# The first token group's front placed inside dense attention's second half

### What is the reference?

```python
o_a = dilated_attention(...)                       # 8 heads x 64, from an input projection of RMSNorm(x)
o_b = dense_attention(q_b, k_b, v_b, 192 ** -0.5)  # 4 heads, 4096 x 4096, softmax
mixed = concat([rms_norm(o_a, gout_a), rms_norm(o_b, gout_b)])
x = x + mixed @ w_out                              # 1024 -> 1024
hq = rms_norm(x, norm_mem_q)
p  = softmax((hq @ w_mq) . mk * 128 ** -0.5)       # 4 heads, 256 memory tokens
x = x + (p @ mv) @ w_mo                            # 512 -> 1024
hf = rms_norm(x, norm_ffn)
x = x + (silu(hf @ w_gate) * (hf @ w_up)) @ w_down # 1024 -> 2816 -> 1024
return rms_norm(x, norm_final)
```

### What does the change do?

The first group's front is cut into 27 pieces, each of which takes one of the score slots: five in each query block from 10 to 14 and two in block 15. On TensorE, a piece's work stands ahead of the pair of key tiles it is attached to; its reader on ScalarE or VectorE frees the slot. Square, log and exponential steps of the two norms (the root as exp of -0.5 log) and the norms' products are attached to later key tiles. The second norm's transposes (L955's kind), the copies of their results and the last block's denominators stay behind dense attention. All of w_out is loaded at the start of the second half, its scaling on GpSimd becomes a `tensor_tensor` product with a broadcast gain, and GpSimd also squares the 8 tiles of the mix of groups 0 and 1, which ScalarE did. The loads of both mixes and of the first x move earlier.

```diff
+    FIRST = ([("sums", 0)] + [("o1", j) for j in range(8)] + [("turn", 0), ("turn", 1), ("mq", 0), ("mq", 1)] + [("S6", h) for h in range(4)]
+             + [("PV6", tt) for tt in range(4)] + [("back", 0)] + [("o2", tt) for tt in range(4)] + [("sums", 1)])
+    FIRST_AT = [(q, m) for q in range(10, 16) for m in (4, 6, 9, 11, 14)]
+    FIRST_AT = dict(zip(FIRST_AT[:26] + [(15, 9)], FIRST))
...
+            if kt % 2 == 0 and (q, kt // 2) in FIRST_AT:
+                SLOTS.append(FIRST_AT[q, kt // 2])
             SLOTS.append((q, kt))
...
# SyncE
         for q in range(16):
             if q == 8:
                 e.wait_ge(sem("mkv"), 6)
-            if q >= 8:
-                if q > 8:
-                    e.wait_ge(sem("wog"), q - 8)
-                e.dma_start(out=wof, in_=w_out[:, q - 8, :]).then_inc(sem("wof"), 16)
-            if q == 10:
-                e.wait_ge(sem("obs0"), 80)
-                load_mix(0)
+                e.wait_ge(sem("eA"), 48)
+                e.wait_ge(sem("eD"), 48)
+                for c in range(8):
+                    if c > 0:
+                        e.wait_ge(sem("wog"), c)
+                    e.dma_start(out=wof, in_=w_out[:, c, :]).then_inc(sem("wof"), 16)
                 for tt in range(4):
                     load_x2(0, tt)
                 e.dma_start(out=gmq, in_=bcast_row(g_memq)).then_inc(sem("gmq"), 16)
+                e.dma_start(out=gff0, in_=bcast_row(g_ffn)).then_inc(sem("gmq"), 16)
+            if q == 9:
+                e.wait_ge(sem("obs0"), 80)
+                load_mix(0)
+            if q == 12:
+                e.wait_ge(sem("obs1"), 80)
+                load_mix(1)
             e.wait_ge(sem("ob"), q + 1)
             e.dma_start(out=ob_d[...], in_=obst[q % 2]).then_inc(sem("obs%d" % (q % 2)), 16)
...
# GpSimd
+        for c in range(8):
+            e.wait_ge(sem("wof"), 16 * (c + 1))
+            e.tensor_tensor(out=wo[:, c, :], in0=wof, in1=gc[:, 5 + c:6 + c].broadcast_to([128, D]), op=ALU.mult).then_inc(sem("wog"), 1)
+        for n in range(2):
+            e.wait_ge(sem("mix"), 32 * (n + 1))
+            if n == 1:
+                e.wait_ge(sem("S6"), 4)
+                e.wait_ge(sem("PV6"), 4)
+            for c in range(8):
+                e.tensor_tensor(out=sq0[n][c], in0=mix[:, c, :], in1=mix[:, c, :], op=ALU.mult).then_inc(sem("msq"), 1)
         for J in range(176):
-            if J == 3:
-                for c in range(8):
-                    e.wait_ge(sem("wof"), 16 * (c + 1))
-                    e.tensor_scalar(out=wo[:, c, :], in0=wof, scalar1=gc[:, 5 + c:6 + c], scalar2=None, op0=ALU.mult).then_inc(sem("wog"), 1)
+            if J < 3:
+                e.wait_ge(sem(("mss", "pre", "o2")[J]), (16, 8, 4)[J])
...
# TensorE: one piece in a slot (two kinds of eight shown)
+        def first_front(kind, j):
+            sl = SLOT_OF[kind, j]
+            b = 2 * (sl % 3)
+            slot_free(sl)
+            if kind == "sums":
+                for c in range(8):
+                    e.wait_ge(sem("msq"), 8 * j + c + 1)
+                    for tt in range(4):
+                        col = 2 * tt + c // 4
+                        ins = e.matmul(out=ps[b][:, col:col + 1], lhsT=sq0[j][c][:, tt * 128:(tt + 1) * 128], rhs=ones[:, 0:1], ...)
+                    ins.then_inc(sem("mss"), 1)
+            if kind == "o1":
+                tt, w = j // 2, j % 2
+                if j == 0:
+                    e.wait_ge(sem("wog"), 8)
+                    e.wait_ge(sem("mix"), 32)
+                for half in range(2):
+                    for c in range(4 * w, 4 * w + 4):
+                        ins = e.matmul(out=ps[b + half], lhsT=mix[:, c, tt * 128:(tt + 1) * 128], rhs=wo[:, c, blk512(half)], ...)
+                ins.then_inc(sem("o1"), 1)
...
# TensorE: the order in a query block, and what stays behind dense attention
                 for m in range(16):
+                    if closed(q, m):
+                        S5(q, 2 * m - 1, 2)
                     if q % 8 > 0 and m == 2:
-                        S5(q, 3, 2)
                         D5(q - 1)
+                    if (q, m) in FIRST_AT:
+                        first_front(*FIRST_AT[q, m])
                     pair5(q, m)
...
+        for tt in range(4):
+            e.wait_ge(sem("pre"), 5 + tt)
+            for c in range(8):
+                ins = e.transpose(out=psT[tt][:, c, :], in_=xn2[tt][:, c * 128:(c + 1) * 128], identity=ident)
+            ins.then_inc(sem("ntr"), 1)
+        D5(15)
...
# VectorE: readers of o1, PV6 and o2 ahead of an add of dense attention
+                    if (q, g + 1) in FIRST_AT and FIRST_AT[q, g + 1][0] in (("PV6",), ("o1", "o2"))[t]:
+                        first_front(*FIRST_AT[q, g + 1])
+                    if 32 * q + kt in DVE_STEPS:
+                        first_norms(*DVE_STEPS[32 * q + kt])
+                    e.wait_ge(sem("P5"), P5_AT[q, kt])
...
# ScalarE, VectorE: the last stage starts at group 0
-        for g in range(-1, 8):
+        for g in range(8):
             for k in range(60):
```

More of the change, by code:

```diff
@@ L274, in build @@
     X = [view(98048, [128, 4, D], F32), view(122624, [128, 4, D], F32)]
+    sq0 = [[view(34816 + c * 1024, [128, 512], BF16) for c in range(8)],
+           [view((24576, 38912)[c // 4] + c % 4 * 1024, [128, 512], BF16) for c in range(8)]]
+    hq0 = view(34816, [128, 8, 512], BF16)
+    mqT0 = view(24576, [128, 4, 512], BF16)
+    PT60 = view(34816, [128, 4, 1024], BF16)
+    moT0 = view(34816, [128, 4, 512], BF16)
+    gff0 = view(28672, [128, D], F32)
     th = [view(118528 + i * 2048, [128, 512], F32) for i in range(2)]
@@ L323, in dists_at, with steps_of @@
         return [(b - 2) * 16 + i for i in range(n) if i * NTILE // 16 == k and (b - 2) * 16 + i < len(DISTS)]
+    FIRST = ([("sums", 0)] + [("o1", j) for j in range(8)] + [("turn", 0), ("turn", 1), ("mq", 0), ("mq", 1)] + [("S6", h) for h in range(4)]
+             + [("PV6", tt) for tt in range(4)] + [("back", 0)] + [("o2", tt) for tt in range(4)] + [("sums", 1)])
+    FIRST_AT = [(q, m) for q in range(10, 16) for m in (4, 6, 9, 11, 14)]
+    FIRST_AT = dict(zip(FIRST_AT[:26] + [(15, 9)], FIRST))
+    PAIR_OF = {piece: 16 * q + m for (q, m), piece in FIRST_AT.items()}
+    def steps_of(name, kind, tile, later):
+        return {2 * PAIR_OF[kind, tile(tt)] + later: (name, tt) for tt in range(4)}
+    ACT_STEPS, DVE_STEPS = {}, {}
+    for norm, kind, tile in ((1, "o1", lambda tt: 2 * tt + 1), (2, "o2", lambda tt: tt)):
+        ACT_STEPS.update(steps_of("square%d" % norm, kind, tile, 5))
+        ACT_STEPS.update(steps_of("log%d" % norm, kind, tile, 6))
+        ACT_STEPS.update(steps_of("root%d" % norm, kind, tile, 7))
+        for K, step_ in steps_of("norm%d" % norm, kind, tile, 8).items():
+            while not 2 <= K % 32 < 29:
+                K += 1
+            DVE_STEPS[K] = step_
     SLOTS = []
@@ L335, in build, with emptied, closed @@
     SLOT_OF = {key: i for i, key in enumerate(SLOTS)}
+    P5_AT = {key: sum(k_ not in PAIR_OF for k_ in SLOTS[:i + 1]) for i, key in enumerate(SLOTS)}
+    def emptied(i):
+        kind, j = SLOTS[i]
+        if kind == "sums":
+            return "rtm", 2 * j + 1
+        if kind in ("o1", "S6", "PV6", "o2"):
+            return {"o1": "r1", "S6": "P6", "PV6": "mo", "o2": "r2"}[kind], j + 1
+        if kind in ("turn", "mq", "back"):
+            return {"turn": "hg", "mq": "mqT", "back": "moT"}[kind], 2 * j + 2
+        return "P5", P5_AT[kind, j]
+    def closed(q, m):
+        return (q % 8 > 0 and m == 2) or (q, m) in FIRST_AT
     DVE_KT = 29
@@ L829, in pair5 @@
             S5(q, a, 0)
-            if m > 0 and (m != 2 or q % 8 == 0):
+            if m > 0 and not closed(q, m):
                 S5(q, a - 1, 2)
@@ L847, in pair5 @@
             PV5(*back, 1, 1)
+        def first_front(kind, j):
+            sl = SLOT_OF[kind, j]
+            b = 2 * (sl % 3)
+            slot_free(sl)
+            if kind == "sums":
+                for c in range(8):
+                    e.wait_ge(sem("msq"), 8 * j + c + 1)
+                    for tt in range(4):
+                        col = 2 * tt + c // 4
+                        ins = e.matmul(out=ps[b][:, col:col + 1], lhsT=sq0[j][c][:, tt * 128:(tt + 1) * 128], rhs=ones[:, 0:1],
+                                       start=(c == 0 and tt == 0), stop=(c == 7), skip_group_check=True)
+                    ins.then_inc(sem("mss"), 1)
[6 more added lines that the diff above has]
+                    for c in range(4 * w, 4 * w + 4):
+                        ins = e.matmul(out=ps[b + half], lhsT=mix[:, c, tt * 128:(tt + 1) * 128], rhs=wo[:, c, blk512(half)],
+                                       start=(c % 4 == 0), stop=(c % 4 == 3))
+                ins.then_inc(sem("o1"), 1)
+            if kind == "turn":
+                for i in range(2):
+                    tt = 2 * j + i
+                    e.wait_ge(sem("pre"), tt + 1)
+                    for c in range(8):
```

(158 more changed lines are left out.)

98 lines of the change are left out of this document (56 added, 42 removed).

### Where does the old version spend its time?

How to read it: one execution, slowest core, us unless ns; L and a number is a source line. 1 busy time by engine, 2 the same in 40 slices (tenths; PEclk the granted TensorE clock), 3 DMA queues, 4 the chain that set the end, 5 groups by cost and what they waited for, 6 DMA issues and landing times.

```text
span 2539.1 us, 48901 instructions; the slowest of 8 cores (2534.7 to 2539.1 us)
## 1 busy us (share of the span) xinstructions
PE 2439.0 (96%) x16728; PEld 1205.6 (47%) x16728; DVE 1502.4 (59%) x1845; ACT 1394.1 (55%) x1835; POOL 359.6 (14%) x411
## 2 busy tenths in 40 slices
PE   5999999998999999999968999999999999999998
PEld 2444444444555555555534444444444444444443
DVE  4667655556999987999934444453444534444442
ACT  5355558887999977999833333433334232333321
POOL 0000011110000001534501201111120211202020
PEclk9999999999999999999988999999999999999999
DMA  8755367557444423200052434243342424433251
GB/s 199 209 151 129 100 140 126 119 114 177 68 65 59 72 39 68 85 26 14 26 160 68 129 98 120 78 151 91 116 125 73 152 75 125 133 104 97 67 149 59
DMA packets 144424, 263.73 MB, mean 104 GB/s; under 512 B 60480, under 2 KB 93632, under 8 KB 141888
## 3 DMA queue, kind: packets, MB, share of 16 engines
q1 hardware_dynamic: 110416, 140.52, 20.5%
q0 software_dynamic: 33776, 120.09, 20.2%
HBM read 240.12 MB, written 65.54 MB: 120 GB/s over the span
## 4 chain that ended last, share of the span: by engine, by line
PE 86%; ACT 4%; DMA 3%; DVE 3%; issue 3%; POOL 1%; SPq 0%; ACTq 0%; DVEq 0%; POOLq 0%
PE psum L1057 12%; PE psum L1033 11%; PE psum L1042 11%; PE psum L651 7%; PE psum L811 7%; PE psum L941 5%; PE psum L684 4%; PE psum L774 3%; PE psum L778 3%; PE psum L782 3%; ACT arena L1261 2%; PE psum L689 2%; PE psum L649 2%; PE psum L964 2%; PE psum L1009 2%
## 5 line engine op out<-in xcount | busy, mean ns | idle before, releaser
L1261 ACT ACTIVATE arena<-psum 128x1024 bf16<-128x1024 f32 x512 | 520.7, 1024 | 41.9 <-PE psum L783 17.6
L1611 DVE TENSOR_TENSOR arena<-arena 128x1024 f32<-128x1024 f32 x400 | 456.8, 1216 | 31.7 <-ACT arena L1261 31.7
L811 PE MATMUL psum<-arena 64*128 64x512 bf16 x2016 | 397.6, 376 | 0.0
L1359 ACT ACTIVATE arena<-psum 128x512 f32<-128x512 f32 x176 | 105.0, 596 | 462.0 <-PE psum L1033 461.8
L1033 PE MATMUL psum<-arena 128*128 128x512 bf16 x1408 | 334.3, 380 | 1.2 <-ACT arena L1342 1.2
L1042 PE MATMUL psum<-arena 128*128 128x512 bf16 x1408 | 332.9, 379 | 0.0
L1057 PE MATMUL psum<-arena 128*128 128x512 bf16 x1408 | 315.6, 379 | 0.0
L1705 DVE SCALAR_TENSOR_TENSOR arena<-arena,psum 128x512 f32<-128x512 f32 x176 | 120.9, 687 | 325.2 <-ACT arena L1359 323.2
L651 PE MATMUL psum<-arena 128*128 128x512 bf16 x960 | 216.5, 383 | 3.9 <-ACT arena L1099 3.9
L1281 ACT ACTIVATE arena<-arena 128x1024 bf16<-128x1024 f32 x96 | 101.0, 1052 | 210.5 <-DVE arena L1689 117.8
L1033 PEld LDWEIGHTS psum<-arena 128*128 128x128 bf16 x1408 | 136.5, 98 | 160.1 <-issue 3.2
(11 more groups left out here) (162 smaller groups left out, 3519.0 us busy)
## 6 DMA issues: line engine op xcount, KB each, us to landing
arena<-wg_bf POOLq DMA_DIRECT2D x176, 256.0 KB, 3.0
arena<-wu_bf POOLq DMA_DIRECT2D x176, 256.0 KB, 3.0
arena<-x SPq DMA_DIRECT2D x64, 512.0 KB, 7.6
out<-arena SPq DMA_DIRECT2D x32, 512.0 KB, 3.4
lat_d<-arena SPq DMA_DIRECT2D x8, 1024.0 KB, 8.4
arena<-wd_bf SPq DMA_DIRECT2D x1, 5632.0 KB, 26.2
wg_bf<-w_gate POOLq DMA_DIRECT2D x7, 768.0 KB, 8.2
wu_bf<-w_up POOLq DMA_DIRECT2D x7, 768.0 KB, 8.4
```

The lines of the kernel that those rows point to most:

```text
L811: ins = e.matmul(out=ps[6 + i], lhsT=vtok[rows, kt, i * 128:(i + 1) * 128], rhs=PT5[G % 4][rows, t, i * 512:(i + 1) * 512], start=(kt == 0 ...
L1261: e.activation(out=PT5[G % 4][:, kt % 2, :], in_=psum[:, SLOT_OF[q, kt] % 3 * 1024:SLOT_OF[q, kt] % 3 * 1024 + 1024], func=AF.Exp, scale=S ...
L1611: e.tensor_tensor(out=own, in0=own, in1=P_, op=ALU.add).then_inc(sem("ad"), 1)
```

### How fast was the old version?

| | before |
|---|---|
| time, median of 3 | 2546.2 us (2543.99 to 2546.55) |
| profiled execution's own time | 2540.67 us |
| span of the profile, slowest core | 2539.1 us |
| TensorE busy | 2439.0 us (96%) |
| VectorE busy | 1502.4 us (59%) |
| ScalarE busy | 1394.1 us (55%) |
| GpSimd busy | 359.6 us (14%) |
| exponentials of dense attention, L1261 | 512 x 1024 ns |
| VectorE adds of dense attention, L1611 | 400 x 1216 ns |

### Faster or slower?

New time over old: 1.0025, so close to no change.

The change made the kernel slightly slower: 2551.4 us against 2547.2 us, medians of 17 runs each, ratio 1.0025 with a 95% interval of 1.0015 to 1.0036. The profiled execution took 2550.5 us with spans of 2533.5 to 2547.8 us.

A forecast was written before the change was run, and what follows sets the result against it. It took nearly full engines in dense attention and the lone 89 us front as bounds: 82 us removed, 41 paid for pieces, gain 41, less 15 to 20 us first-piece wait, net about 25; 2520 us, range 2499 to 2556.

The forecast's parts named there:

- 16 of these 30 us: First piece in dense attention's second half: waiting 15 to 20 us for GpSimd and loads, cutting the gain from 41 to 25.
- What bounds the stretch, and what goes away: Behind dense attention: first group's front runs alone for 89 us; about 7 us of transposes and copies stay, 82 go.
- The wait of the first piece: Fourth pair of block 10: first piece waits 15 to 20 us for GpSimd's scalings and squares and the loads in sequence.
- 6 us per scaling beside VectorE: GpSimd in dense attention's second half: new scaling form estimated at about 6 us each, between 2.9 and 17.3 us.
- with VectorE idle: GpSimd's scaling in the kernel before: read as 2.9 us with VectorE idle, 17.3 us beside it.
- GpSimd's load on VectorE: Dense attention's second half: only GpSimd's wait beside VectorE was priced; VectorE's about 29 us of piece work could nearly be held.
- The pieces' price: Dense attention's second half: pieces cost some 39 us on full TensorE, 41 us with a few stalls.
- few stalls at slot hand-overs: Score slots of dense attention's second half: a few stalls raise the pieces' cost from some 39 to 41 us.
- The other side: First piece: scaling as slow as before, TensorE stands some 50 us, then lowered clock, about 2554 us; slower by over 0.2%: 0.20.

### Why was the prediction wrong?

It forecast 2520 us, 27 us faster; the kernel took 2551.4 us, 4 us slower. The main cause is GpSimd's new work inside dense attention's second half: with its arithmetic left out (w_out's gains and the squares of the first two mixes) the kernel took 2521.6 us where the changed kernel took 2551.8 us on the same chip. That is 30 us, more than the rest of the change gains (about 23 us, by the ratio of 0.9909). Leaving it out also freed the loads that stood in sequence with the scalings; no run took away the one without the other. The prediction had counted 16 of these 30 us, 41 for the pieces that took 54, and nothing for loads behind dense attention that cost 4.

- **What bounds the stretch, and what goes away: right.** The prediction said that the first group's front alone took 89 us and that about 7 of them would stay, so that 82 would go. Measured from dense attention's end to the first gate matmul: 88.6 us before, 5.2 us after, 83.4 us less.
- **The wait of the first piece: the chain right, the size right only by luck.** The prediction put 15 to 20 us on the wait for the eight scalings, the store of query block 8, the load of the mix and the eight squares. The block with the first piece took 67.3 us, and 49.2 us without GpSimd's arithmetic: 18 us. But the first piece's wait for its squares was 7.5 us of that (5.9 to 9.1 us over the cores). 4.8 us were TensorE's wait at the block's head for the denominators of the block before, the longest part of it (3.5 us) for VectorE's last sum, and most of the rest is a lowered clock: after each of these waits TensorE ran at a granted clock of 0.50 (1.2 GHz) for 5 to 6 us. The prediction's 6 us per scaling beside VectorE was not what happened either: one took 20.6 us, the others 2.0 to 2.8 us, with DMA loads of 3.5 to 10.4 us between them. And the 2.9 us that it read as a scaling "with VectorE idle" had two adds of 1.22 us beside its last 1.8 us, the first of them at 969.04 us.
- **GpSimd's load on VectorE: the missing term.** The prediction let GpSimd wait for VectorE, as the row of a 17.3 us scaling showed, and never the reverse. The reverse holds too: adds that took 1.22 us took 2.91 us beside a scaling and 2.05 us beside a square. The block before the first piece, which holds no piece, went from 37.5 to 42.0 us, and the block with the second mix's squares took 54.6 instead of 47.8 us. Together 11 us, beside the 4.8 us above, which are also gone without GpSimd's arithmetic. With only the second mix's squares put on ScalarE, that block fell to 47.8 us and the next grew by 1 to 2. The Trainium skill, SBUF — State Buffer, section "Who interferes with whom", states that a VectorE instruction with two SBUF inputs contends with a GpSimd instruction that reads SBUF, and that the order of issue decides who is blocked. By that rule the prediction would have had a cost on both sides. The trace agrees that both sides wait, with adds of 2.05 and 2.91 us on one and a scaling of 20.6 us on the other; it does not agree that the order alone decides it, since the scaling that waited through 16 adds and the ones of 2.0 to 2.7 us that made an add wait had all started while an add was running.
- **The pieces' price: mis-sized.** The prediction counted 39 us of TensorE work and 2 us for hand-overs, 41 in all. Without GpSimd's arithmetic the second half took 351.6 us against 297.8: 53.8 us. The work was sized well (eight matmuls of 512 columns took 1.83 us as a piece, sixteen 3.56 us; the pieces sum to about 38 us). The other 16 us, about 0.6 us per piece, were put at 2. They are not mainly stalls, as the prediction's "few stalls at slot hand-overs" would have it: TensorE's idle time in the half rose from 2.2 to 7.4 us, and its busy time from 295.6 to 344.1 us, 10 us more than the pieces' work. The extra was least where ScalarE reads the pieces (9.2 us of TensorE work made the block 10.7 us longer, with 0.1 us idle), more where VectorE does (8.3 us of work, 12.0 us longer, with 1.6 us idle). In one such wait the chain runs for 8 us over VectorE's adds and norm product before it reads the piece. Why TensorE's own busy time grew is open; no run took VectorE's share away or moved the pieces to other places.
- **Behind dense attention: a term that was left out.** From the first gate matmul to the end took 1191.1 us instead of 1187.5 us on core 3, the slowest before. The x of group 1, the 5632 KB of w_down, two gains and the FFN tiles were loaded beside the lone front before; now they are asked for inside the first FFN group, and the second group's front waits for x (15.0 us in the chain, 5.0 us of TensorE's time). With the x loads put ahead of the last store, a tile of w_up took 20.4 us instead and nothing was won. That bandwidth and not order is the cause is what this suggests; no run made the loads smaller.
- **The other side.** The prediction named a first piece held for 50 us, at 2554 us, as the strongest way to be slower. The time is near that figure by another route, and that is luck: the first piece's wait was 7.5 us.

The sum on the core with the longest span before: 83.4 us gained, against 53.9 us for the pieces, 31.7 us for GpSimd and 3.6 us behind: 5.8 us lost. The split between the pieces and GpSimd is read from the kernel without GpSimd's arithmetic.

### What carries over to other kernels?

Work moved from an idle stretch into one where three engines are busy for 93% of the time or more costs more than its own length: count the work of the fullest engine and add to it for each piece (0.6 us here), more where its reader has a long queue of its own. Before giving GpSimd work beside a VectorE that streams two-input operations, price both directions: what GpSimd waits, and what VectorE then waits. And when a lone stretch is removed, list the loads that ran beside it, since they come back at the head of the next stage.

### What did the runs show of the hardware that was not expected?

- GpSimd against VectorE is lopsided and erratic. Beside adds that follow each other without a gap one scaling took 20.6 us and ended only when the query block's adds did, with the adds at their usual 1.21 us; the scalings after it took 2.0 to 2.8 us, and beside five of them an add took 2.91 us. The runs do not show what decides which of the two happens.
- The price on the other side differed with the product: beside the form with a per-partition scalar an add took 2.05 us, beside the two-input form with a broadcast operand 2.91 us, beside squares of 512 elements 2.05 us.
- One chip granted TensorE 0.87 to 0.94 of its clock in part of dense attention's first half (700 to 960 us) where others granted 1.00 in the same stretch, and there the kernel before took 2596.6 to 2606.5 us instead of 2540.4 to 2550.2 us. On that chip the variants that keep all of the change but one detail were faster than before (0.9912 with the x loads moved, interval 0.9877 to 0.9947), and from 1140 to 1330 us the variants ran at a granted clock of 0.99 to 1.00. That the pieces' small waits kept the clock up there is a guess; there is no trace of the kernel before from that chip.
